# A mixture-of-experts block: scatter of 32 whole rows in place of 128 quarter rows, and another order of the work around it

### What does this kernel compute?

```python
def moe(h, w_router, b_router, w1, b1, w2, b2):
    xf = h.reshape(-1, D_)
    logits = (xf @ w_router).astype(jnp.float32) + b_router.astype(jnp.float32)
    top_val, top_idx = lax.top_k(logits, TOP_K)
    gates = jax.nn.softmax(top_val, axis=-1)
    ...
    def expert_block(args):
        tok, e = args
        xb = xf[tok]
        act = clamped_swiglu(xb @ w1[e] + b1[e])
        return act @ w2[e] + b2[e]
    ...
    y = y.reshape(-1, D_).astype(jnp.float32) * buf_g[:, None]
    out = jax.ops.segment_sum(y, buf_tok, num_segments=T)
```

### What was edited?

The sum in DRAM has whole rows of 1024 in place of quarters. A block's outputs are written by four VectorE operations of 32 partitions each into one tile of 32 partitions x 1024, and one scatter adds 32 rows of 4 KB. The index of a scatter is worked out on its own. The loads of the remaining weights of the first two experts now stand behind the stores of `h` and `xf`, the tables, and the second transpose. The gather of block g+4 stands ahead of the scatter of block g. VectorE turns the hidden layer behind the outputs of the block before, and all `down` products use one PSUM bank; TensorE's slot product stands ahead of `down`. The stores of zeros to the spare rows are gone; rows of `res` and `stage` are written there instead.

```diff
@@ build
-        acc = nc.dram_tensor("accd", [Q * (T + SLOTS), QD], F32, kind="Internal").ap()
+        acc = nc.dram_tensor("accd", [T + SLOTS, D], F32, kind="Internal").ap()
...
-        yb = [work[:, (6 + b) * QD:(7 + b) * QD] for b in range(2)]
+        yb = [work[b * SLOTS:(b + 1) * SLOTS, 6 * QD:10 * QD] for b in range(2)]
@@ sync
-            sp.wait_ge(zeros_ready, 9)
-            sp.dma_start(acc[Q * T:Q * T + P, :], zmask[0][:, 0:QD]).then_inc(spare_out, 16)
-            sp.dma_start(xfd[Q * T:Q * T + P, :], zmask[0][:, 0:QD]).then_inc(spare_out, 16)
...
-                sp.dma_start(token_tile(acc, t),
+                sp.dma_start(acc[t * P:(t + 1) * P, :],
                              res[:, t, :]).then_inc(h_out, 16)
...
-            sp.wait_ge(xg_in[0], 16)
+            sp.dma_start(acc[T:T + SLOTS, :], res[0:SLOTS, 0, :]).then_inc(h_out, 16)
+            sp.dma_start(xfd[Q * T:Q * T + P, :], stage[1][:, 0:QD]).then_inc(xf_out[TT - 1], 16)
+            sp.wait_ge(h_out, 16 * (TT + 1))
+            for t in range(TT):
+                sp.wait_ge(xf_out[t], 32 if t == TT - 1 else 16)
+            sp.wait_ge(tab_ready, 1)
+            sp.wait_ge(xT_ready, 2)
             sp.dma_start(w2d(0, 1), w2v(0, 1)).then_inc(w2_full[0][1], 16)
-            sp.wait_ge(h_out, 16 * TT)
             w1_load(1, 1)
             w1_load(1, 3)
             for c in range(2):
                 sp.dma_start(w2d(1, c), w2v(1, c)).then_inc(w2_full[1][c], 16)
 
-            sp.wait_ge(tab_ready, 1)
@@ gpsimd
-                pool.wait_ge(y_ready, 2 * n + 2)
+                pool.wait_ge(y_ready, 5 * n + 5)
...
-                    ap=sidc[:, b:b + 1], axis=0), in_=yb[b], in_offset=None,
+                    ap=sidc[0:SLOTS, b:b + 1], axis=0), in_=yb[b], in_offset=None,
                     compute_op=ALU.add).then_inc(y_out, 16)
...
-            for n in (2, 3):
+            for n in (2, 3, 4):
...
             scatter(0, 0)
-            pool.wait_ge(xT_ready, 3)
-            gather(4, 0)
...
                     with pool.If(g < nb):
+                        pool.wait_ge(xT_ready, g + 3)
+                        gather(g + 4, 1 - b)
                         pool.wait_ge(added, g + 1)
                         pool.wait_ge(y_out, g * 16)
                         nc.gpsimd.tensor_tensor(sm[:, 21:22], ones1, ones1, ALU.mult).then_inc(added, 1)
                         scatter(g, 1 - b)
-                        pool.wait_ge(xT_ready, g + 3)
-                        gather(g + 4, 1 - b)
@@ vector
+                nc.vector.tensor_scalar(c6[:, 8:9], c6[:, 5:6], ca[:, C_R:C_R + 1], ca[:, C_R:C_R + 1],
+                                        ALU.mult, ALU.subtract).then_inc(list_step, 1)
...
-                nc.vector.tensor_scalar(sidx[:, bass.ds(n, 1)], c6[:, 6:7], float(Q), c6[:, 7:8], ALU.mult, ALU.add)\
+                nc.vector.tensor_tensor(sidx[:, bass.ds(n, 1)], c6[:, 6:7], c6[:, 8:9], ALU.subtract)\
...
-                nc.vector.tensor_scalar(yb[b], PS[:, 4 + 2 * b, 0:QD], gates[:, bass.ds(n, 1)], None, ALU.mult)\
-                    .then_inc(y_ready, 1)
+                for c in range(Q):
+                    rows = slice(c * SLOTS, (c + 1) * SLOTS)
+                    nc.vector.tensor_scalar(yb[b][:, c * QD:(c + 1) * QD], PS[rows, 4, 0:QD],
+                                            gates[rows, bass.ds(n, 1)], None, ALU.mult).then_inc(y_ready, 1)
...
                         with dve.If(g + 1 < nb):
                             hidden(g + 1, 1 - b, i + 1)
-                            turn_hidden(g + 1, 1 - b)
...
-                        outputs(g, b)
                         slot_rows(g + 4, b, i + 2)
                         slot_list(g + 5)
+                        outputs(g, b)
+                        with dve.If(g + 1 < nb):
+                            turn_hidden(g + 1, 1 - b)
+                        dve.nop()
                         selector(g + 2, b)
@@ tensor
-                        last = mm(PS[group(n), 4 + 2 * b, 0:QD], actT[:, k, :],
+                        last = mm(PS[group(n), 4, 0:QD], actT[:, k, :],
...
-                pe.wait_ge(sel_ready, g + 1)
+                slot_product(g + 4)
+                pe.wait_ge(sel_ready, g + 2)
...
                 pe.wait_ge(actT_ready, g + 1)
-                down(g, at_place, par, b)
-                slot_product(g + 4)
+                down(g, at_place, par)
```

More of the change, by code:

```diff
@@ L59 @@
 STRIDE = 17
-C_ID, C_SLOT, C_EXP, C_D, C_B, C_CM, C_CA = 0, 128, 160, 161, 162, 163, 164
-NCA = 165
+C_ID, C_SLOT, C_EXP, C_D, C_B, C_R, C_CM, C_CA = 0, 128, 160, 161, 162, 163, 164, 165
+NCA = 166
 T_IE, T_IG, T_THR = 0, 32, 32 + NG
@@ L106, in shape_constants @@
     a[:, C_B] = spare
+    a[:, C_R] = T + np.arange(P) % SLOTS
     b = np.zeros((P, NCB), np.float32)
@@ L299, in build @@
         sidc = sb("sidc", [P, 2], I32)
-        c6 = sb("c6", [P, 8])
+        c6 = sb("c6", [P, 9])
         sm = sb("sm", [P, 50])
@@ L337, in build @@
         xf_out = [sem(f"xf_out{t}") for t in range(TT)]
-        spare_out, h_out, xfT_done, xfT_ready = sem("spare_out"), sem("h_out"), sem("xfT_done"), sem("xfT_ready")
+        h_out, xfT_done, xfT_ready = sem("h_out"), sem("xfT_done"), sem("xfT_ready")
         lg_done, e4_in, e4_ready, msk_ready = sem("lg_done"), sem("e4_in"), sem("e4_ready"), sem("msk_ready")
@@ L451, in _ @@
             sp.wait_ge(qk_ready, len(units) - sum(is_v))
-            sp.wait_ge(spare_out, 32)
             for t in range(TT):
@@ L512, in _ @@
             for t in range(TT):
-                sp.dma_start(fh[:, t, :], token_tile(acc, t)).then_inc(x_in[t], 16)
+                sp.dma_start(fh[:, t, :], acc[t * P:(t + 1) * P, :]).then_inc(x_in[t], 16)
             for t in range(TT):
@@ L595, in scatter @@
                 pool.wait_ge(scatter_turn, n + 1)
-                pool.wait_ge(y_ready, 2 * n + 2)
+                pool.wait_ge(y_ready, 5 * n + 5)
                 nc.gpsimd.tensor_tensor(sm[:, 37:38], ones1, ones1, ALU.mult).then_inc(scatter_turn, 1)
                 pool.indirect_dma_start(out=acc, out_offset=bass.IndirectOffsetOnAxis(
-                    ap=sidc[:, b:b + 1], axis=0), in_=yb[b], in_offset=None,
+                    ap=sidc[0:SLOTS, b:b + 1], axis=0), in_=yb[b], in_offset=None,
                     compute_op=ALU.add).then_inc(y_out, 16)
-            pool.wait_ge(spare_out, 32)
             for t in range(TT):
-                pool.wait_ge(xf_out[t], 16)
+                pool.wait_ge(xf_out[t], 32 if t == TT - 1 else 16)
             gather(0, 0)
@@ L608, in _ @@
             nb = pool.value_load(btabi[0:1, NE - 1:NE], min_val=1, max_val=MAXBLK)
-            for n in (2, 3):
+            for n in (2, 3, 4):
                 pool.wait_ge(xT_ready, n - 1)
                 gather(n, n % 2)
-            pool.wait_ge(h_out, 16 * TT)
+            pool.wait_ge(h_out, 16 * (TT + 1))
             nc.gpsimd.tensor_tensor(sm[:, 37:38], ones1, ones1, ALU.mult).then_inc(scatter_turn, 1)
@@ L1178, in slot_rows @@
                 nc.vector.tensor_copy(c6[:, 0:6], PS[:, 5, 0:6]).then_inc(list_step, 1)
-                dve.wait_ge(list_step, 4 * n + 1)
+                dve.wait_ge(list_step, 5 * n + 1)
                 nc.vector.tensor_scalar(c6[:, 6:7], c6[:, 4:5], float(P), c6[:, 3:4], ALU.mult, ALU.add)\
@@ L1183, in slot_rows @@
                                         ALU.mult, ALU.add).then_inc(list_step, 1)
+                nc.vector.tensor_scalar(c6[:, 8:9], c6[:, 5:6], ca[:, C_R:C_R + 1], ca[:, C_R:C_R + 1],
+                                        ALU.mult, ALU.subtract).then_inc(list_step, 1)
                 nc.vector.tensor_scalar(gates[:, bass.ds(n, 1)], c6[:, 0:1], c6[:, 1:2], c6[:, 2:3],
                                         ALU.add, ALU.add).then_inc(list_step, 1)
-                dve.wait_ge(list_step, 4 * n + 4)
+                dve.wait_ge(list_step, 5 * n + 5)
                 nc.vector.tensor_scalar(gidx[:, b:b + 1], c6[:, 6:7], float(Q), c6[:, 7:8], ALU.mult, ALU.add)\
                     .then_inc(list_ready, 1)
-                nc.vector.tensor_scalar(sidx[:, bass.ds(n, 1)], c6[:, 6:7], float(Q), c6[:, 7:8], ALU.mult, ALU.add)\
+                nc.vector.tensor_tensor(sidx[:, bass.ds(n, 1)], c6[:, 6:7], c6[:, 8:9], ALU.subtract)\
                     .then_inc(idx_kept, 1)
[L1192 to L1196, removed]
             dve.wait_ge(rank_done, 2)
@@ L1222, in _ @@
             slot_list(1)
-            turn_rows(0, 0)
             step(nc.vector.scalar_tensor_tensor(ptab[:, :], prow[:, 2:NG], float(AHEAD), prow[:, 0:NG - 2],
@@ L1234, in selector, with turn_rows @@
                                         egf[:, bass.ds(n, 1)], None, ALU.is_equal).then_inc(sel_ready, 1)
+            def turn_rows(b, r):
+                dve.wait_ge(xg_in[b], r * 16 + 16)
+                nc.vector.transpose(xT.rearrange("p (c j) s -> p c j s", j=2),
```

(20 more changed lines are left out.)

### What did one profiled run look like?

How to read it: one execution, slowest core, us unless ns; L and a number is a source line. 1 busy time by engine, 2 the same in 40 slices (tenths; PEclk the granted TensorE clock), 3 DMA queues, 4 the chain that set the end, 5 groups by cost and what they waited for, 6 DMA issues and landing times.

```text
span 1396.4 us, 35488 instructions
## 1 busy us (share of the span) xinstructions
PE 1261.0 (90%) x12994; PEld 566.6 (41%) x12995; DVE 590.6 (42%) x2076; ACT 245.7 (18%) x418; POOL 311.4 (22%) x475
## 2 busy tenths in 40 slices
PE   7999999989679985999899989995999699989982
PEld 4656666555223431443343324441443144434431
DVE  2113333663644441444345434451444244434444
ACT  2012223433101110111111101110111011101103
POOL 5310000002122221222222222221222122222221
PEclk9999999999799997999999989998999799999996
DMA  9520002508698999999999999999999999999996
GB/s 327 146 57 1 1 0 83 224 20 326 252 377 359 414 414 420 417 414 415 414 414 414 415 415 369 408 415 414 418 415 416 418 415 414 414 414 414 414 415 239
DMA packets 59632, 459.18 MB, mean 329 GB/s; under 512 B 8692, under 2 KB 19572, under 8 KB 35028
## 3 DMA queue, kind: packets, MB, share of 16 engines
q1 hardware_dynamic: 43268, 436.12, 75.5%
q0 software_dynamic: 15952, 22.36, 7.0%
q10 hardware_dynamic: 384, 0.31, 0.1%
HBM read 440.26 MB, written 18.51 MB: 329 GB/s over the span
## 4 chain that ended last, share of the span: by engine, by line
PE 73%; DMA 20%; DVE 3%; issue 2%; ACT 1%; DVEq 0%; POOL 0%; ACTq 0%; SPq 0%; POOLq 0%
PE PS L1689 34%; DMA sb_arena<-in_w 19%; PE PS L1716 16%; PE PS L1356 4%; PE PS L1362 4%; PE PS L1359 2%; PE PS L1360 2%; PE PS L1556 2%; PE PS L1696 1%; PE PS L1407 1%; PE PS L1529 1%; DMA xfd<-sb_arena 1%; PE PS L1459 1%; PE PS L1659 1%; PE PS L1505 1%
## 5 line engine op out<-in xcount | busy, mean ns | idle before, releaser
L1689 PE MATMUL PS<-sb_arena,sb_work 128*32 128x512 f32 x5184 | 602.1, 615 | 76.7 <-DMA sb_arena<-in_w 66.3
L1689 PEld LDWEIGHTS PS<-sb_arena,sb_work 128*32 128x32 f32 x5184 | 161.3, 112 | 442.5 <-issue 350.2
L1716 PE MATMUL PS<-sb_arena,sb_work 128*32 128x256 f32 x5184 | 296.7, 381 | 0.2 <-DMA sb_arena<-in_w 0.2
L1716 PEld LDWEIGHTS PS<-sb_arena,sb_work 128*32 128x32 f32 x5184 | 167.2, 111 | 107.7 <-issue 2.8
L1248 DVE TENSOR_SCALAR sb_work<-PS 128x256 f32<-128x256 f32 x81 | 34.3, 423 | 355.9 <-PE PS L1696 355.9
L822 ACT ACTIVATE PS<-sb_work 128x256 f32<-128x256 f32 x81 | 31.4, 388 | 854.4 <-DVE sb_work L1248 854.4
L625 POOL TENSOR_TENSOR sb_sm<-sb_sm 128x1 f32<-128x1 f32 x80 | 15.6, 195 | 621.6 <-DMA accd<-sb_work,sb_sidc 621.6
L598 POOL DMA_INDIRECT accd<-sb_work,sb_sidc x81 | 129.0, 1593 | 33.9 <-issue 33.1
L1159 DVE TENSOR_SCALAR sb_slots<-sb_ca,sb_b,sb_rk 128x128 bf16<-128x128 f32 x340 | 96.3, 354 | 59.3 <-issue 59.3
L831 ACT ACT_TABLE_LOAD x81 | 103.9, 1283 | 1.4
L1241 DVE STREAM_TRANSPOSE sb_work<-sb_work 128x256 f32<-128x256 f32 x81 | 53.5, 660 | 119.2 <-PE PS L1716 118.6
(11 more groups left out here) (259 smaller groups left out, 1032.5 us busy)
## 6 DMA issues: line engine op xcount, KB each, us to landing
sb_arena<-in_w SPq DMA_DIRECT2D x192, 2048.0 KB, 26.0
sb_arena<-in_w_in SPq DMA_DIRECT2D x6, 2048.0 KB, 21.0
sb_arena<-in_x SPq DMA_DIRECT2D x8, 512.0 KB, 7.9
sb_arena<-in_w_out SPq DMA_DIRECT2D x2, 2048.0 KB, 12.1
accd<-sb_arena SPq DMA_DIRECT2D x4, 512.0 KB, 9.1
xfd<-sb_arena SPq DMA_DIRECT2D x4, 512.0 KB, 6.5
sb_arena<-accd SPq DMA_DIRECT2D x4, 512.0 KB, 5.4
out<-sb_arena SPq DMA_DIRECT2D x4, 512.0 KB, 3.5
```

The costliest lines, as they stand in the source:

```text
L1689: last = mm(PS[group(c), b, :].rearrange("p (a n) -> p a n", a=4), xT[:, k, :], w[:, k, :, c, :], start=k == 0, stop=False)
L1716: last = mm(PS[group(n), 4 + 2 * b, 0:QD], actT[:, k, :], w[:, k, n * QD:(n + 1) * QD], start=False, stop=k == KT - 1)
```

### How long did it take before?

| | before |
|---|---|
| median of 3 | 1390.38 us (1389.44 to 1398.24) |
| the profiled execution | 1398.24 us |
| its span | 1396.4 us |
| TensorE busy | 1261.0 us (90%) |
| VectorE busy | 590.6 us (42%) |
| GpSimd busy | 311.4 us (22%) |
| ScalarE busy | 245.7 us (18%) |
| DMA, mean over the span | 329 GB/s |
| hardware queue of the weights | 43268 packets, 436.12 MB, 75.5% of 16 engines |
| software queue of gathers and scatters | 15952 packets, 22.36 MB, 7.0% of 16 engines |

### What did the forecast say?

The prediction took the DMA engines to bound the expert stage, with TensorE nearly as busy. From 1390.4 us it took 12 us for cheaper scatters and added 7 us (6 late loads, 1 end): 1385 us, range 1366 to 1400 us.

### What happened to the run time?

Change in run time: +0.73%.

The changed kernel takes 1403.77 us (median of 5, 1399.77 to 1405.57) beside 1393.78 us for the kernel before (median of 5, 1389.44 to 1398.24). The ratio is 1.0073, with a 95% interval of 1.0052 to 1.0094. The profiled execution of the changed kernel has a span of 1403.6 us, that of the kernel before 1396.4 us. Each ratio here comes from the timed runs of both kernels and is not the quotient of the two medians; the two differ by up to 0.16%.

What follows compares the result with a forecast made beforehand.

Steps and rivals of the forecast that it cites:

- The expert stage is bound by the DMA engines: From 500 to 1340 us two queues fill the DMA engines, 92.6% and 9.3%; a cheaper scatter buys at most about 61.9 us.
- The gain is 12 us: In the expert stage, 4 KB scatter pieces free 10 to 21 us of DMA time; 60 to 80% counts, 12 us.
- half of the queue's time at 45 us: Scatters' half of the software queue's time: 39 of 78 us from 500 to 1340 us, about 45 over the expert stage.
- The late loads cost 6 us: At the expert stage's start, five 2 MB loads wait for the second transpose; part of the idle returns, 6 us lost.
- the forecast's 12 us: At the expert stage's start, the DMA engines stand idle some 12 us more while five loads wait until 381.78 us.
- VectorE and GpSimd have idle time in every block: In every block, this idle time should make four output operations, the other orders and the single PSUM bank cost nothing.
- The end costs 1 us more: At the end of the kernel, the last block's outputs add 1 us.
- The strongest way to a slower kernel: First two experts' late weights stop TensorE for all 12 us, and 4 KB accumulating writes are no cheaper: about 1404 us.

### Why was the prediction wrong?

The forecast was 1385 us, 5 us less than before; it became 10 us more, with the ratio at 1.0073 (1.0052 to 1.0094).

The main cause: the change makes the first blocks of the expert stage start badly, in two ways that overlap. First, five loads of weights wait for the tables and for the second transpose, so they start 25.6 us after the last store of `xf` in place of 8.9 us, and the DMA engines stand idle some 12 us (a share of 0.08, 0.00 and 0.52 in the three stretches of 5 us from 370 us, where it was 0.91 to 1.02). Second, VectorE builds the lists of blocks 2 and 3 before it handles the first block's hidden layer, so that TensorE stands 4.60 us where it stood 1.16 us, and then runs the second block's first product in 8.52 in place of 7.07 us, a part of it at the lower clock (0.70 granted from 380 to 385 us, where it was 1.00). With both put back, and all the rest of the change kept, the kernel fell from 1.0073 to 1.0014 times the kernel before (0.9997 to 1.0031), that is 8.2 of the 10.2 us, give or take 3.8 us. The rest is the difference of a longer end (+5.6 us in the profile) and a shorter middle (-6.0 us), and it can't be told from nothing.

Point by point:

- *The expert stage is bound by the DMA engines; a cheaper scatter buys time.* Right. The software queue's share from 500 to 1340 us fell from 9.3% to 8.2%, 78.1 to 68.9 us.
- *The gain is 12 us: 10 to 21 us of DMA time are freed, and 60 to 80% of that is kept.* The freed time is inside its range, 13.5 us over the whole span (97.7 to 84.2 us); the gain is sized too high. (The forecast put half of the queue's time at 45 us; half of 97.7 us is 49 us, a small difference.) The middle of the expert stage became shorter by 6.0 us, and by 5.3 to 9.4 us in the three runs that kept the loop and changed only the start, which is 39 to 70% of the 13.5 us. Only a part of the 13.5 us is freed in the middle (9.2 us from 500 to 1340 us), and of that 6.0 us would be 65%; the rest lies in the start and the end, which became longer. The queue as a whole went from 229 to 263 GB/s (18.10 MB in 68.9 us) beside weights at 426 GB/s (330.52 MB in 775 us).
- *The late loads cost 6 us.* Right in kind, and about right in size: alone, in the kernel before, they start 12.3 us later and cost 4.3 us (ratio 1.0031, 1.0020 to 1.0042). In the changed kernel they start 16.7 us later, more than the forecast's 12 us, as VectorE's new order also delays the second transpose; to put them back there gave 5.7 us, give or take 3.7 us.
- *VectorE and GpSimd have idle time in every block, so the four output operations, the other orders and the single PSUM bank cost nothing.* This is the step that failed. VectorE has idle time on average over the loop, but not at every place. In the first two blocks its order is on the path: with only the first block's hidden layer put back ahead of the lists, the loads still late, the kernel took 1398.55 us, a ratio of 1.0023 (1.0005 to 1.0042), 7.0 us less than with the whole change, give or take 3.9 us. In the old loop order the idle time was not enough even in the loop: with the scatter of whole rows, its index and its four output operations, and loads, first steps and loop order put back, the kernel took 1416.79 us, a ratio of 1.0146 (1.0117 to 1.0175), as TensorE found a hole of about 0.7 us in nearly every block (56.1 us in 77 waits). So the new order makes the new scatter bearable, and it costs time at both ends. The single PSUM bank was not tried by itself; in the loop of the changed kernel TensorE never stood at the selector's wait that guards it, except once, in the last block (2.63 us).
- *The end costs 1 us more.* It cost 5.6 us in the profile (20.7 in place of 15.1 us from the last block's first product to the reload of the sum), and the profiles of three more kernels with the changed loop have 19.9 to 20.6 us. The 4 KB scatter with its four output operations explains 1.9 to 2.0 us of that, as the two kernels that had it with the old loop order took 17.0 and 17.1 us (a second kernel with the old end took 15.9 us, by which it would be 1.1 to 1.2 us). The rest is the order: TensorE waits 1.26 us for a list that no block uses and 2.63 us for the selector behind the outputs of the block before, and then runs the last product in 6.23 in place of 3.63 us at a granted clock of 0.50.
- *The strongest way to a slower kernel: about 1404 us, because the late loads stop TensorE for all of 12 us and the scatter gets no cheaper.* The time came out so, by another way, and that is luck: the scatter did get cheaper, and the loads cost about half of that.

How the 8.2 us of the start are divided between late loads and first steps stays open. Each put back alone gives most of it (5.7 and 7.0 us), so the two are not to be added up. That both delay the same stream of weights would explain it; no run shows it. Two smaller waits at the start were never put back: 1.73 us for the first transpose, which now stands behind the tables, and 3.21 us for a list, as the slot product now stands ahead of the first block's second product, which then took 5.35 in place of 3.66 us.

### What carries over to other kernels?

Slack of an engine is a matter of place: read it at the first and the last trip of a loop, where no neighbouring block hides the work, and at the instruction that another engine's queue is held by, not from the busy share. Where a loop's order is changed, try the first steps and the last trip in the old one: here that was worth 7.0 us at the first steps, and at the last trip it was not tried by itself. When a transfer is made cheaper, price the engine work that packs it: here one operation of 0.44 us became four of 2.0 us in all, and in the old loop order the kernel with the cheaper scatter was 1.46% slower than the one without.

### What did the runs show of the hardware?

- A VectorE operation on 32 partitions takes no less time than one on 128: `TENSOR_SCALAR` from PSUM with 256 elements per partition took 478 ns on average on 32 partitions and 442 ns on 128. The same outputs in four pieces took 2.0 us in place of 0.44 us.
- An accumulating scatter of 4 KB pieces is cheaper than one of 1 KB pieces, but the software queue stays slow: 3.81 in place of 4.37 us of DMA time per MB, gathers of 1 KB rows among it, where the weights' queue needs 775 us for 330.52 MB, 2.35 us per MB. The Trainium skill, page "DMA: Bandwidth & Descriptors", section "Why small descriptors are slow (HBM only)", puts a fixed overhead of some 3 cycles on each packet, beside one cycle for 32 bytes. An estimate by that page is 35 cycles for 1 KB and 131 for 4 KB, a saving of 6% on the scatters' bytes; the trace shows more, 13% on scatters and gathers together, although the gathers kept their 1 KB rows.
- Short idle times of TensorE cost twice. After a stretch of 4 us with 0.28 us of work the granted clock was 0.50 for the next product, which took 6.23 in place of 3.63 us.
